# Five of the eight input tiles of a convolution layer multiplied as float32r halves

## The chip, the cores and the metric

The kernel runs on the eight cores of one Trainium2 chip, one program on all of them. Each core works out 64 of the 512 tokens and everything that these need of the tokens before them, so no core waits for another. The time is that of the slowest core in microseconds (us) on the device. Three runs gave 361.94 to 362.41 us, median 362.06.

## The reference

Two layers on x (512 tokens, 1024 channels, float32). Layer 0 is a causal Conformer convolution, layer 1 windowed attention; each is followed by a squared-ReLU MLP of width 4096, and each branch begins with an RMS norm. What this case touches is the first half of layer 0:

```python
h = rms_norm(x, norm_g)
u = h @ w_in + b_in                      # 1024 -> 2048
a, gate = jnp.split(u, 2, axis=-1)
u = a * jax.nn.sigmoid(gate)
u = depthwise_causal_conv(u, dw, width=31) + dw_b
u = jax.nn.silu(layer_norm(u, ln_g, ln_b))
return u @ w_out + b_out
```

## The kernel before

Channels lie on the 128 partitions and tokens along the free axis: 192 token columns (W), and 222 (WU) ahead of the convolution, which looks 30 tokens back. The weights are cut in 85 chunks of 1 MB, 128 x 2048 floats each. SyncE fetches them in order into a ring of places, a chunk as soon as the one that held its place has been used. Chunks 0 to 7 are `w_in`, 8 to 11 the output projection, 12 to 27 and 28 to 43 the first MLP up and down, the rest is layer 1.

**The input tiles.** A loop over m = 0 to 7 makes 128 channels of the gate and the same 128 of the value from chunk m: on TensorE `plain_tile` twice, each eight plain float32 matmuls of 222 columns over the eight channel blocks of the operand. The product with 1/rms, `R` ("rstd"), comes only when a bank is read. Behind tile m stands `conv_taps(m - 2)`, the depthwise convolution of the tile two back: 32 small matmuls with diagonal blocks ("diag") against four copies of the gated tile, each shifted by one token and stacked on the partitions ("stack"). I call tile m and the tap group behind it slot m.

**Between the engines**, for tile m: VectorE scales the gate (`gate_scaled`), ScalarE takes its sigmoid ("gate"), GpSimd masks it (`gate_masked`), VectorE scales the value and multiplies the two (`u_done`; the tile is "glu"), four DMAs copy it into the stack, and TensorE may run its taps. VectorE then adds a bias to the taps' output ("conv", `conv_tile`). GpSimd builds the diagonals of tile m + 1 behind the mask of tile m; they go into a ring of three, so they wait for the taps of tile m - 2. GpSimd also adds up the first four convolution tiles ("conv_first_sum"); TensorE turns this sum into a first mean (L474) between tile 6 and taps 4. With it GpSimd subtracts four times (L1105), and VectorE's convolution tile 4 waits for that (L898). Tile 7's gate stands behind that on VectorE. The layer norm's sums follow (L480 to L492), eight matmuls that fill a pause, and the output projection.

**Order of DMAs.** ScalarE issues all four shifted copies of a tile behind its sigmoid. SyncE issues weight chunks 0 to 3 at the start and then waits for the stack of tile m to land before it issues one more (`BEHIND_STACK`), so that copies don't queue behind a megabyte.

**Halves.** The first MLP (chunks 12 to 43) is multiplied in float32r: each float32 is the sum of a high and a low part. ScalarE copies a chunk to float32r ("w_hi", L672), VectorE subtracts that from the chunk in two pieces ("w_lo", L845), and the operand has its two parts side by side. TensorE multiplies the high weights with both parts in one matmul of 384 columns, left half high and right half low, and the low weights with the high part in one of 192 (`split_product`, L419 and L421). ScalarE copies the right half out of the bank and VectorE adds it to the left.

## Time and profile before

| what | us |
|---|---|
| median of three runs | 362.06 |
| the profiled execution, whole | 362.15 |
| its span on the slowest core (core 6) | 360.4 |
| spans of the eight cores | 358.4 to 360.4 |
| TensorE busy | 342.3 (95%) |
| VectorE busy | 165.3 (46%) |
| ScalarE busy | 131.0 (36%) |
| GpSimd busy | 81.7 (23%) |
| input tiles and convolution, from tile 2 to the layer norm, 24.7 to 90 us | 65.3 |

The span goes from the first to the last instruction of a core. The granted TensorE clock is 0.998 to 1.000 of full speed on all cores. Busy shares are means over stages with different limits: in the stretch of the input tiles VectorE is busy 15.5 of 65.3 us and ScalarE 10.0.

### The profile page before, as it was taken

To read this page: it belongs to the slowest core of one execution; us is meant where nothing else is said; L and a number is where in the kernel's file an instruction comes from. 1 tells how busy PE (TensorE), PEld (TensorE's weight loads), DVE (VectorE), ACT (ScalarE), POOL (GpSimd) and SP (SyncE) were. 2 spreads that over 40 slices of the span, in tenths; PEclk is the share of its full clock that TensorE was granted. 3 is DMA by queue.
4 is the path that set the end of the run, shared out by engine and by line. 5 is a ranking of instruction groups with operands and counts; after the bars stand their busy time and mean duration, and the time that the engine had idled before them with its cause. 6 is when DMAs were issued, how large, how long until landed. Compare 5 with 4: busy or idle time off the path is not lost.

```text
span 360.4 us, 5889 instructions; the slowest of 8 cores (358.4 to 360.4 us)
## 1 busy us (share of the span) xinstructions
PE 342.3 (95%) x2428; PEld 279.6 (78%) x2428; DVE 165.3 (46%) x274; ACT 131.0 (36%) x222; POOL 81.7 (23%) x91
## 2 busy tenths in 40 slices
PE   2899999999999999999999999999998889999995
PEld 2798888887998999999999999999963633333331
DVE  1353211123565899889895756575227700101000
ACT  2121000025644666665765464634123611311000
POOL 0045333336200487434446000000010000000000
PEclk9999999999999999999999999999999999999999
DMA  6945956646996799999999547585999999999971
GB/s 118 344 156 154 242 175 186 192 151 176 309 336 259 266 306 336 337 343 349 254 348 345 187 194 264 192 270 187 338 332 319 350 341 343 346 345 346 336 261 29
DMA packets 20091, 96.06 MB, mean 267 GB/s; under 512 B 2352, under 2 KB 8416, under 8 KB 9312
## 3 DMA queue, kind: packets, MB, share of 16 engines
q1 hardware_dynamic: 13936, 90.85, 75.3%
q10 hardware_dynamic: 6096, 4.81, 5.6%
q8 instruction: 19, 0.31, 0.4%
q14 instruction: 8, 0.07, 0.1%
q0 software_dynamic: 32, 0.02, 0.0%
HBM read 91.78 MB, written 0.29 MB: 255 GB/s over the span
## 4 chain that ended last, share of the span: by engine, by line
PE 88%; DVE 5%; DMA 3%; ACT 2%; issue 1%; SPq 0%; DVEq 0%
PE bank L419 27%; PE bank L397 19%; PE bank L430 18%; PE bank L421 12%; PE bank L442 6%; DMA w_raw_in_hi<-in_w_all 3%; DVE w_lo L845 1%; ACT w_hi L672 1%; PE bank L592 1%; PE bank L636 1%; DVE probs L1028 1%; PE bank L610 1%; DVE k_root L981 0%; DVE ln_rstd L917 0%; DVE operand L930 0%
## 5 line engine op out<-in xcount | busy, mean ns | idle before, releaser
L845 DVE TENSOR_TENSOR w_lo<-w_raw,w_hi 128x1024 fp32r<-128x1024 f32 x64 | 80.1, 1278 | 24.8 <-ACT w_hi L672 24.7
L419 PE MATMUL bank<-operand,w_hi 128*128 128x384 f32 x256 | 73.9, 363 | 0.7 <-DVE operand L930 0.7
L419 PE MATMUL bank<-hidden,w_hi 128*128 128x384 f32 x256 | 73.5, 360 | 0.0
L672 ACT ACTIVATE w_hi<-w_raw 128x2048 fp32r<-128x2048 f32 x32 | 61.1, 1910 | 17.4 <-PE bank L421 17.3
L421 PE MATMUL bank<-hidden,w_lo 128*128 128x192 f32 x256 | 64.3, 251 | 0.0
L421 PE MATMUL bank<-operand,w_lo 128*128 128x192 f32 x256 | 63.9, 250 | 0.0
L421 PEld LDWEIGHTS bank<-hidden,w_lo 128*128 128x128 f32 x256 | 49.0, 191 | 0.0
L421 PEld LDWEIGHTS bank<-operand,w_lo 128*128 128x128 f32 x256 | 48.8, 191 | 0.0
L419 PEld LDWEIGHTS bank<-operand,w_hi 128*128 128x128 f32 x256 | 48.0, 187 | 0.9 <-DVE operand L930 0.9
L419 PEld LDWEIGHTS bank<-hidden,w_hi 128*128 128x128 f32 x256 | 48.1, 188 | 0.0
L1120 POOL TENSOR_TENSOR hidden<-relu_squared,hidden 128x192 fp32r<-128x192 f32 x32 | 33.3, 1048 | 59.7 <-ACT hidden L727 59.7
L397 PE MATMUL bank<-operand_in,w_raw_in_hi 128*128 128x222 f32 x96 | 22.7, 399 | 8.0 <-DMA w_raw_in_hi<-in_w_all 8.0
L397 PEld LDWEIGHTS bank<-operand_in,w_raw_in_hi 128*128 128x128 f32 x96 | 20.5, 219 | 9.6 <-DMA w_raw_in_hi<-in_w_all 8.6
L1071 POOL TENSOR_TENSOR diag<-tap_columns,consts 128x1024 f32<-128x1024 f32 x8 | 15.3, 1912 | 32.7 <-DMA consts<-in_consts 17.6
L442 PE MATMUL bank<-stack,diag 128*32 128x192 f32 x512 | 22.3, 327 | 0.0
L397 PE MATMUL bank<-conv,w_raw 128*128 128x192 f32 x128 | 21.0, 327 | 0.9 <-ACT conv L713 0.9
L397 PEld LDWEIGHTS bank<-conv,w_raw 128*128 128x128 f32 x128 | 20.7, 190 | 1.2 <-issue 1.1
L687 ACT ACTIVATE gate<-gate_scaled,params 128x222 f32<-128x222 f32 x8 | 3.8, 480 | 45.1 <-DVE gate_scaled L874 28.3
L442 PEld LDWEIGHTS bank<-stack,diag 128*32 128x32 f32 x512 | 15.9, 110 | 5.5 <-issue 1.8
L743 ACT ACTIVATE right_half<-bank 128x192 f32<-128x192 f32 x32 | 10.5, 330 | 25.3 <-PE bank L421 23.2
L397 PE MATMUL bank<-operand_in,w_raw_in_lo 128*128 128x222 f32 x96 | 18.7, 352 | 0.0
L397 PEld LDWEIGHTS bank<-operand_in,w_raw_in_lo 128*128 128x128 f32 x96 | 17.9, 189 | 0.6 <-issue 0.6
(181 smaller groups left out, 370.4 us busy)
## 6 DMA issues: line engine op xcount, KB each, us to landing
w_raw<-in_w_all SPq DMA_DIRECT2D x65, 1024.0 KB, 11.5
w_raw_in_lo<-in_w_all SPq DMA_DIRECT2D x9, 1024.0 KB, 16.2
w_raw_in_hi<-in_w_all SPq DMA_DIRECT2D x8, 1024.0 KB, 14.3
stack<-glu ACTq DMA_DIRECT2D x32, 110.0 KB, 3.5
w_raw_in_residual<-in_w_all SPq DMA_DIRECT2D x2, 1024.0 KB, 23.0
w_raw_in_hi<-in_w_all SPq DMA_DIRECT2D x4, 256.0 KB, 8.9
residual<-in_x_t SPq DMA_DIRECT2D x4, 222.0 KB, 7.6
squares<-bias_scratch ACTq DMA_DIRECT2D x2, 384.0 KB, 13.7
```

What stands on the lines that cost most here:

```text
L397: return pe.matmul(bank[:, 0:width], raw_pair(c)[:, k, j * P:(j + 1) * P], operand, start=start, stop=stop)
L419: pe.matmul(bank[:, 0:2 * W], wh[:, kk, js], operand.rearrange("p h t -> p (h t)"), start=start, stop=False)
L421: return pe.matmul(bank[:, 0:W], wl[:, kk, js], operand[:, 0, :], start=False, stop=stop)
L430: mm = pe.matmul(bank[h * OWN:(h + 1) * OWN, :], operand[:, k, :], wide[:, kk, h * 512:(h + 1) * 512], start=k == 0, stop=k == last)
L442: mm = pe.matmul(PS[4 + m % 2][q * QUARTER:(q + 1) * QUARTER, 0:W], DG[m % STACK_RING][:, g, q, :], STACK[m % STACK_RING][:, q, SHIFTS * g ...
L592: mm = pe.matmul(PS[j // 2][:, (j % 2) * (W + 1):(j % 2) * (W + 1) + W], QZ[:, j, :], KD[:, j // 4, :], start=False, stop=j % 2 == 1)
L672: act.activation(hi_of(c)[:], raw(c)[:], ACT.Copy).then_inc(w_hi_done, 1)
L687: act.activation(SG[:], TG[:], ACT.Sigmoid, bias=par("b_in", KT + m)).then_inc(gate_done, 1)
L743: act.activation(C[t % 2][:], PS[t % 4][:, W:2 * W], ACT.Copy).then_inc(half_out, 1)
L845: ins = dve.tensor_tensor(out=lo_of(c)[:, cols], in0=raw(c)[:, cols], in1=hi_of(c)[:, cols].bitcast(F32), op=ALU.subtract)
L1071: pool.tensor_tensor(out=DG[m % STACK_RING][:].rearrange("p g q c -> p (g q) c"), in0=DW[:, m * GROUPS * SHIFTS:(m + 1) * GROUPS * SHIFTS] ...
L1120: pool.tensor_tensor(out=H[:, t, 1, :], in0=V[t % 2][:], in1=H[:, t, 0, :].bitcast(F32), op=ALU.subtract).then_inc(h_lo, 1)
```

## The change

Tiles 0 to 2 stay plain. For tiles 3 to 7 both the operand and the chunk are cut in float32r halves, and TensorE runs `split_tile`: eight pairs of matmuls of 444 and 222 columns for each half of the tile. ScalarE makes the operand's high halves behind its squares, VectorE the low ones ahead of the reciprocal of the norm. Chunks 3 to 7 are split during tiles 1 to 5 (`SPLIT_AT`): ScalarE in two pieces, one on either side of its shifted copies, VectorE behind the tile's glu. The right halves of the banks are copied by ScalarE and added by VectorE (`right_half`, `scaled`). ScalarE issues two of the four shifted copies and SyncE the other two; SyncE's for tile m + 1 stand ahead of its wait for the stack of tile m. One more chunk is fetched at the start, and the ring's places are dealt out anew (the operand's plain form and some small buffers move in memory too).

On ScalarE, tiles 2 and 3 of the kernel before ("w_raw" is a chunk as it landed, numbers behind a name are buffers):

```order
L687 ACTIVATE gate<-gate_scaled,params 128x222
L336 DMA stack_101<-glu_98 32x4x220 x4
L687 ACTIVATE gate<-gate_scaled,params 128x222
L336 DMA stack_99<-glu_96 32x4x220 x4
L687 ACTIVATE gate<-gate_scaled,params 128x222
```

and with the change:

```order
L721 ACTIVATE gate<-gate_scaled,params 128x222
L698 ACTIVATE w_hi_66<-w_raw_50 128x1024
L343 DMA stack_115<-glu_112 32x4x220 x2
L698 ACTIVATE w_hi_66<-w_raw_50 128x1024
L732 ACTIVATE gate_right_half<-bank 128x222
L721 ACTIVATE gate<-gate_scaled,params 128x222
L732 ACTIVATE value_right_half<-bank 128x222
L698 ACTIVATE w_hi_70<-w_raw_51 128x1024
L343 DMA stack_113<-glu_110 32x4x220 x2
L698 ACTIVATE w_hi_70<-w_raw_51 128x1024
```

The copies went from four to two, with a piece of a chunk's high part on either side of them, and the sigmoid has a right half's copy before and after it.

On VectorE, from glu of tile 2 to glu of tile 3 before:

```order
L886 SCALAR_TENSOR_TENSOR glu_98<-value_scaled,params,gate_masked 128x222
L892 TENSOR_SCALAR conv<-bank,params 128x192
L874 TENSOR_TENSOR gate_scaled<-bank,rstd 128x222
L879 TENSOR_TENSOR value_scaled<-bank,rstd 128x222
L886 SCALAR_TENSOR_TENSOR glu_96<-value_scaled,params,gate_masked 128x222
```

and with the change, one instruction further:

```order
L947 SCALAR_TENSOR_TENSOR glu_112<-value_scaled,params,gate_masked 128x222 [waits value_scaled,gate_masked]
L894 TENSOR_TENSOR w_lo_67<-w_raw_50,w_hi_66 128x1024 [waits w_hi_done] x2
L953 TENSOR_SCALAR conv<-bank,params 128x192 [waits pe_conv]
L930 TENSOR_TENSOR gate_scaled<-bank,gate_right_half 128x222 [waits gate_right,gate_done,tile_mm]
L931 TENSOR_TENSOR gate_scaled<-gate_scaled,rstd 128x222 [waits dve_step]
L930 TENSOR_TENSOR value_scaled<-bank,value_right_half 128x222 [waits value_right,u_done,tile_mm]
L931 TENSOR_TENSOR value_scaled<-value_scaled,rstd 128x222 [waits dve_step]
L947 SCALAR_TENSOR_TENSOR glu_110<-value_scaled,params,gate_masked 128x222 [waits stack_landed0,value_scaled,gate_masked]
L894 TENSOR_TENSOR w_lo_71<-w_raw_51,w_hi_70 128x1024 [waits w_hi_done] x2
```

Chunk 4's low part ("w_lo_67") now stands between glu of tile 2 and the convolution's eviction, and so ahead of everything for tile 3; scaling is two instructions for each half.

The diff, without the memory layout, the rest of the dealing of places and the semaphores' declarations:

```diff
--- before.py
+++ after.py
@@ -57,6 +57,11 @@
 
 RAW_RING = 11
 SPLIT_RING = 3
+
+
+PLAIN_IN = 3
+SPLIT = list(range(PLAIN_IN, C_OUT)) + list(range(C_UP0, C_KV))
+NTH_SPLIT = {c: n for n, c in enumerate(SPLIT)}
 EXTRA = 2
 
 _cols = dict(conv_g=KT, b_in=2 * KT, dw_b=KT, ln_g=KT, ln_b=KT, b_out=KT, attn_g=KT,
@@ -79,7 +84,8 @@
 
 
 FIRST_PARTS = 4
-FIRST_CHUNKS = 4
+SPLIT_AT = {1: 3, 2: 4, 3: 5, 4: 6, 5: 7}
+FIRST_CHUNKS = 5
 BEHIND_STACK = (1, 1, 1, 1, 1, 1, 0, 1)
 
 
@@ -88,28 +94,18 @@
 
 def places():
 
-    free = [(s, None) for s in first_raw] + [(s, None) for s in range(RAW_RING)]
+    first = [(RAW_RING + 2 + n, None) for n in range(PLAIN_IN)] + [(s, None) for s in range(RAW_RING)]
+    n_first = len(first)
+    released = list(range(PLAIN_IN, C_OUT + 2)) + [C_UP0, C_OUT + 2, C_UP0 + 1, C_OUT + 3] + list(range(C_UP0 + 2, C_KV))
...
...
@@ -316,13 +323,13 @@
                 eng.wait_ge(w_landed[PLACE[c]], 16 * LANDED[c])
 
         def hi_of(c):
-            return WH[(c - C_UP0) % SPLIT_RING]
+            return WH[NTH_SPLIT[c] % SPLIT_RING]
 
         def lo_of(c):
-            return WL[(c - C_UP0) % SPLIT_RING]
+            return WL[NTH_SPLIT[c] % SPLIT_RING]
 
         def split_of(c):
-            return w_split[(c - C_UP0) % SPLIT_RING], (c - C_UP0) // SPLIT_RING + 1
+            return w_split[NTH_SPLIT[c] % SPLIT_RING], NTH_SPLIT[c] // SPLIT_RING + 1
 
         def stacked(m):
             return stack_landed[m % STACK_RING], 16 * SHIFTS * (m // STACK_RING + 1)
@@ -375,7 +382,10 @@
             for c in range(2, FIRST_CHUNKS):
                 chunk(c)
             c = FIRST_CHUNKS
+            shifted_copies(sp, 0, range(SHIFTS // 2, SHIFTS))
             for m in range(KT):
+                if m + 1 < KT:
+                    shifted_copies(sp, m + 1, range(SHIFTS // 2, SHIFTS))
                 sp.wait_ge(*stacked(m))
                 for _ in range(BEHIND_STACK[m]):
                     chunk(c)
@@ -416,9 +426,15 @@
                 view = "p (k n) -> p k n"
                 wh, wl = hi_of(c)[:].rearrange(view, k=KT), lo_of(c)[:].rearrange(view, k=KT)
                 js = slice(j * P, (j + 1) * P)
-                pe.matmul(bank[:, 0:2 * W], wh[:, kk, js], operand.rearrange("p h t -> p (h t)"), start=start,
+                width = operand.shape[2]
+                pe.matmul(bank[:, 0:2 * width], wh[:, kk, js], operand.rearrange("p h t -> p (h t)"), start=start,
                           stop=False)
-                return pe.matmul(bank[:, 0:W], wl[:, kk, js], operand[:, 0, :], start=False, stop=stop)
+                return pe.matmul(bank[:, 0:width], wl[:, kk, js], operand[:, 0, :], start=False, stop=stop)
+
+            def split_tile(c, j, bank, operands):
+                for k in range(KT):
+                    mm = split_product(bank, c, j, k, operands[k], k == 0, k == KT - 1)
+                mm.then_inc(tile_mm, 1)
 
             def rows_product(c, bank, k0, operand, last):
 
@@ -458,13 +474,23 @@
                     pe.wait_ge(sq_sum, 1)
                     pe.matmul(PS[7][:, 0:WU], ONES, SQ[:, 0, :], start=True, stop=True).then_inc(stat_mm, 1)
                     continue
-                landed(pe, c)
+                if m < PLAIN_IN:
+                    landed(pe, c)
+                else:
+                    pe.wait_ge(*split_of(c))
+                    pe.wait_ge(ain_lo, KT)
                 if m >= 2:
                     pe.wait_ge(gate_scaled, m - 1)
-                plain_tile(c, 1, gate, AC, WU)
+                if m < PLAIN_IN:
+                    plain_tile(c, 1, gate, AC, WU)
+                else:
+                    split_tile(c, 1, gate, [t[:] for t in AIN])
                 if m >= 2:
                     pe.wait_ge(value_scaled, m - 1)
-                plain_tile(c, 0, value, AC, WU)
+                if m < PLAIN_IN:
+                    plain_tile(c, 0, value, AC, WU)
+                else:
+                    split_tile(c, 0, value, [t[:] for t in AIN])
                 if m == 1:
                     pe.wait_ge(bias_landed, 32)
                     pe.matmul(PS[6][0:HEADS, 0:WINDOW], RELB[:], OHOT[:], start=True, stop=True).then_inc(bias_mm, 1)
@@ -659,23 +685,31 @@
             act.dma_start(PAR[:], params).then_inc(params_landed, 16)
             act.preload_act_table(ACT.Sqrt)
 
+            def hi_part(c, part, parts):
+                n = NTH_SPLIT[c]
+                if part == 0:
+                    landed(act, c)
+                    if 0 < n < SPLIT_RING:
+
+                        act.wait_ge(tile_mm, used(n))
+                    elif n >= SPLIT_RING:
+                        act.wait_ge(tile_mm, used(SPLIT[n - SPLIT_RING]))
+                cols = slice(part * CHUNK // parts, (part + 1) * CHUNK // parts)
+                ins = act.activation(hi_of(c)[:, cols], raw(c)[:, cols], ACT.Copy)
+                if part == parts - 1:
+                    ins.then_inc(w_hi_done, 1)
+
             def hi_of_chunk(c):
-                if c >= C_KV:
-                    return
-                landed(act, c)
-                n = c - C_UP0
-                if n < SPLIT_RING:
-
-                    act.wait_ge(tile_mm, used(2 * n + 1))
-                else:
-                    act.wait_ge(tile_mm, used(c - SPLIT_RING))
-                act.activation(hi_of(c)[:], raw(c)[:], ACT.Copy).then_inc(w_hi_done, 1)
+                if c < C_KV:
+                    hi_part(c, 0, 1)
 
             for k in range(KT):
                 if k % (KT // FIRST_PARTS) == 0:
                     act.wait_ge(x_landed[k // (KT // FIRST_PARTS)], 16)
                 act.activation(SQ[:, k, :], XIN[:, k, :], ACT.Square).then_inc(sq_done, 1)
             act.wait_ge(params_landed, 16)
+            for k in range(KT):
+                act.activation(AIN[k][:, 0, :], XIN[:, k, :], ACT.Identity, scale=par("conv_g", k)).then_inc(ain_hi, 1)
             act.wait_ge(stat_mm, 1)
             act.activation(R[:], PS[7][:, 0:WU], ACT.Sqrt, scale=1.0 / D, bias=par("eps")).then_inc(root_done, 1)
             act.preload_act_table(ACT.Sigmoid)
@@ -690,9 +724,24 @@
                 act.wait_ge(yc_done, m + 1)
                 act.activation(SQ[:, m, 0:W], Y[:, m, :], ACT.Square).then_inc(ysq_done, 1)
 
+            def right_half(m, j, dst, free, done):
+                act.wait_ge(tile_mm, 2 * m + 1 + j)
+                if m > PLAIN_IN:
+                    act.wait_ge(free, m)
+                bank = PS[2 * (m % 2) + 1 - j]
+                act.activation(dst[:], bank[:, WU:2 * WU], ACT.Copy).then_inc(done, 1)
+
             for m in range(KT):
+                if m >= PLAIN_IN:
+                    right_half(m, 0, CG, gate_scaled, gate_right)
                 gate(m)
-                shifted_copies(act, m, range(SHIFTS))
+                if m >= PLAIN_IN:
+                    right_half(m, 1, CV, value_scaled, value_right)
+                if m in SPLIT_AT:
+                    hi_part(SPLIT_AT[m], 0, 2)
+                shifted_copies(act, m, range(SHIFTS // 2))
+                if m in SPLIT_AT:
+                    hi_part(SPLIT_AT[m], 1, 2)
                 if m == LN_FIRST + LAG:
                     act.wait_ge(mean_mm, 1)
                     act.activation(MU[:], PS[6][:, 0:W], ACT.Copy, scale=1.0 / (LN_FIRST * P)).then_inc(mean_done, 1)
@@ -841,11 +890,11 @@
                 if c >= C_KV:
                     return
                 cols = slice(part * CHUNK // parts, (part + 1) * CHUNK // parts)
-                dve.wait_ge(w_hi_done, c - C_UP0 + 1)
+                dve.wait_ge(w_hi_done, NTH_SPLIT[c] + 1)
                 ins = dve.tensor_tensor(out=lo_of(c)[:, cols], in0=raw(c)[:, cols],
                                         in1=hi_of(c)[:, cols].bitcast(F32), op=ALU.subtract)
                 if part == parts - 1:
-                    ins.then_inc(w_split[(c - C_UP0) % SPLIT_RING], 1)
+                    ins.then_inc(w_split[NTH_SPLIT[c] % SPLIT_RING], 1)
 
             dve.memset(ONES, 1.0).then_inc(ones_ready, 1)
             for s in range(U_RING):
@@ -863,21 +912,33 @@
                 if width > 1:
                     step(dve, ins)
             ins.then_inc(sq_sum, 1)
+            for k in range(KT):
+                dve.wait_ge(ain_hi, k + 1)
+                dve.scalar_tensor_tensor(out=AIN[k][:, 1, :], in0=XIN[:, k, :], scalar=par("conv_g", k),
+                                         in1=AIN[k][:, 0, :].bitcast(F32), op0=ALU.mult,
+                                         op1=ALU.subtract).then_inc(ain_lo, 1)
             dve.wait_ge(root_done, 1)
             step(dve, dve.reciprocal(R[:], R[:]))
             dve.sem_inc(r_done, 1)
+
+            def scaled(m, j, dst, right, right_done, done):
+                bank = PS[2 * (m % 2) + 1 - j]
+                if m < PLAIN_IN:
+                    dve.tensor_tensor(out=dst[:], in0=bank[:, 0:WU], in1=R[:], op=ALU.mult).then_inc(done, 1)
+                    return
+                dve.wait_ge(right_done, m - PLAIN_IN + 1)
+                step(dve, dve.tensor_tensor(out=dst[:], in0=bank[:, 0:WU], in1=right[:], op=ALU.add))
+                dve.tensor_tensor(out=dst[:], in0=dst[:], in1=R[:], op=ALU.mult).then_inc(done, 1)
 
             def gated(m):
                 dve.wait_ge(tile_mm, 2 * m + 1 if m else 2)
                 if m:
                     dve.wait_ge(gate_done, m)
-                dve.tensor_tensor(out=TG[:], in0=PS[2 * (m % 2) + 1][:, 0:WU], in1=R[:],
-                                  op=ALU.mult).then_inc(gate_scaled, 1)
+                scaled(m, 0, TG, CG, gate_right, gate_scaled)
                 dve.wait_ge(tile_mm, 2 * m + 2)
                 if m:
                     dve.wait_ge(u_done, m)
-                dve.tensor_tensor(out=VS[:], in0=PS[2 * (m % 2)][:, 0:WU], in1=R[:],
-                                  op=ALU.mult).then_inc(value_scaled, 1)
+                scaled(m, 1, VS, CV, value_right, value_scaled)
                 dve.wait_ge(gate_masked, m + 1)
                 dve.wait_ge(value_scaled, m + 1)
                 if m >= U_RING:
@@ -905,6 +966,8 @@
                     dve.wait_ge(bias_mm, 1)
                     dve.tensor_copy(RVT[:, WINDOW + 1:2 * WINDOW + 1],
                                     PS[6][0:HEADS, 0:WINDOW]).then_inc(rows_done, 1)
+                if m in SPLIT_AT:
+                    lo_of_chunk(SPLIT_AT[m])
                 if m >= LAG:
                     conv_tile(m - LAG)
             conv_tile(KT - 2)
```

## Rows read from the trace of the kernel before

**Rows 1.** The chain that ended last, whole span: start us, us, what.
```profile
33.72 6.21 PE bank L397 x32
...
66.77 0.33 PE bank L474 x2
...
76.05 5.34 PE bank L442 x128
81.38 1.17 PE bank L480 x6
82.56 2.74 PE bank L442 x64
...
259.34 5.22 PE bank L397 x32
```

**Rows 2.** Timeline of VectorE, first 115 us: start, us, engine, line, operation, names [idle before].
```profile
13.81 2.16 DVE L861 TENSOR_TENSOR squares<-squares 128x888 f32<-128x888 f32 x3
19.02 1.54 DVE L867 RECIPROCAL rstd<-rstd 128x222 f32<-128x222 f32 x1 [3.04 <-ACT rstd L680]
...
22.37 2.08 DVE L886 SCALAR_TENSOR_TENSOR glu<-value_scaled,params,gate_masked 128x222 f32<-128x222 f32 x1 [0.98 <-POOL gate_masked L1086]
...
34.62 2.08 DVE L886 SCALAR_TENSOR_TENSOR glu<-value_scaled,params,gate_masked 128x222 f32<-128x222 f32 x1 [3.21 <-POOL gate_masked L1086]
...
36.96 0.39 DVE L874 TENSOR_TENSOR gate_scaled<-bank,rstd 128x222 f32<-128x222 f32 x1
...
40.61 0.45 DVE L886 SCALAR_TENSOR_TENSOR glu<-value_scaled,params,gate_masked 128x222 f32<-128x222 f32 x1 [0.25 <-POOL gate_masked L1086]
...
100.46 2.36 DVE L845 TENSOR_TENSOR w_lo<-w_raw,w_hi 128x1024 fp32r<-128x1024 f32 x2
```

**Rows 3.** Timeline of GpSimd (POOL), first 115 us.
```profile
18.08 1.91 POOL L1071 TENSOR_TENSOR diag<-tap_columns,consts 128x1024 f32<-128x1024 f32 x1 [17.63 <-DMA consts<-in_consts]
21.68 0.65 POOL L1086 TENSOR_TENSOR gate_masked<-gate,consts 128x222 f32<-128x222 f32 x1 [1.69 <-ACT gate L687]
22.30 1.91 POOL L1071 TENSOR_TENSOR diag<-tap_columns,consts 128x1024 f32<-128x1024 f32 x1
...
42.78 1.91 POOL L1071 TENSOR_TENSOR diag<-tap_columns,consts 128x1024 f32<-128x1024 f32 x1 [2.20 <-PE bank L442]
...
71.82 2.23 POOL L1105 TENSOR_TENSOR conv<-conv,ln_first_mean 128x192 f32<-128x192 f32 x4
```

**Rows 4.** Timeline of ScalarE (ACT; ACTq issues DMAs), first 115 us.
```profile
46.33 0.48 ACT L687 ACTIVATE gate<-gate_scaled,params 128x222 f32<-128x222 f32 x1 [6.50 <-DVE gate_scaled L874]
49.88 4.24 ACTq L336 DMA_DIRECT2D stack<-glu  x4
...
77.05 2.53 ACTq L336 DMA_DIRECT2D stack<-glu  x4
...
97.86 1.89 ACT L672 ACTIVATE w_hi<-w_raw 128x2048 fp32r<-128x2048 f32 x1
```

**Rows 5.** Page, costliest groups, whole span: busy us, mean ns | idle before.
```profile
L845 DVE TENSOR_TENSOR w_lo<-w_raw,w_hi 128x1024 fp32r<-128x1024 f32 x64 | 80.1, 1278 | 24.8 <-ACT w_hi L672 24.7
L743 ACT ACTIVATE right_half<-bank 128x192 f32<-128x192 f32 x32 | 10.5, 330 | 25.3 <-PE bank L421 23.2
```

**Rows 6.** Timeline of TensorE, first split tile of the MLP.
```profile
111.42 0.36 PE L419 MATMUL bank<-operand,w_hi 128*128 128x384 f32 x1
...
114.86 0.36 PE L419 MATMUL bank<-operand,w_hi 128*128 128x384 f32 x1
```

**Rows 7.** Timeline of all engines in the MLP, 123 to 127 us.
```profile
123.62 1.23 DVE L845 TENSOR_TENSOR w_lo<-w_raw,w_hi 128x1024 fp32r<-128x1024 f32 x1 [0.33 <-ACT w_hi L672]
...
123.92 1.39 POOL L1120 TENSOR_TENSOR hidden<-relu_squared,hidden 128x192 fp32r<-128x192 f32 x1 [2.63 <-ACT hidden L727]
...
125.28 0.52 POOL L1129 TENSOR_TENSOR squares<-squares 128x192 f32<-128x192 f32 x1
```

**Rows 8.** Timeline of SyncE, the transfer issued once the last stack has landed.
```profile
82.40 0.43 SPq L383 DMA_DIRECT2D consts<-in_consts  x1
```

More of the change, by code:

```diff
@@ L111, in places @@
         if c < n_first:
-            s, b = free[c]
+            s, b = first[c]
         elif released:
@@ L166, in build @@
         base[0] = operand
-        AC = sb("operand_in", [P, KT, WU])
+        AIN = [sb(f"operand_in_split{k}", [P, 2, WU], F32R) for k in range(KT - 2)]
+        assert base[0] <= after_operand
         base[0] = operand
@@ L199, in build @@
         base[0] = region
+        base[0] = late_in_conv
+        AC = sb("operand_in", [P, KT, WU])
+        after_operand_in = base[0]
+        base[0] = region
+        MU = sb("ln_first_mean", [P, W])
+        DM = sb("ln_mean_rest", [P, W])
+        DM2 = sb("ln_mean_rest_squared", [P, W])
+        RL = sb("ln_rstd", [P, W])
+        assert base[0] >= after_operand_in
+        AIN += [sb(f"operand_in_split{k}", [P, 2, WU], F32R) for k in range(KT - 2, KT)]
+        CG, CV = sb("gate_right_half", [P, WU]), sb("value_right_half", [P, WU])
         Y = sb("conv", [P, KT, W])
@@ L363, in chunk @@
                     sp.wait_ge(xb_done, 1)
-                elif before is not None and C_UP0 <= before < C_KV and PLACE[c] < RAW_RING:
+                elif before in NTH_SPLIT and PLACE[c] < RAW_RING:
                     sp.wait_ge(*split_of(before))
```

21 lines of the change are left out of this document (4 added, 17 removed).

## The prediction

> **What bounds the kernel now.** I read the chain of waits first. From 33.72 us, where input tile 3 starts, to the end of the last convolution group (82.56 + 2.74 = 85.3 us) it is TensorE and nothing else: one slot is a tile of 6.21 us and a tap group of 2.74 us, 8.95 us in all [rows 1]. The sums, the layer norm and the output projection behind it hang on that end. So this stage pays for each us that TensorE saves, as long as nobody else becomes late. Then the timelines of the three other engines in the same stage, to see how late they are. VectorE has little to do: a product of 0.39 us for each half, a masked product "glu" of 0.45 us [rows 2]. ScalarE has one sigmoid of 0.48 us and the four shifted copies, whose issue holds it for 2.5 to 4.2 us [rows 4]. GpSimd masks the gate (0.65 us) and builds the next diagonals (1.91 us); from tile 3 on these wait for the taps two tiles back, as at 42.78 us [rows 3]. Everybody waits for TensorE.
>
> One row decides what follows. "glu" takes 0.45 us at 40.61, but 2.08 us at 22.37 and at 34.62 us [rows 2]. At 22.30 us a GpSimd diagonal product starts and runs 1.91 us [rows 3], and the glu that starts 0.07 us later ends when it ends. The same shows where VectorE starts first: at 123.62 us a weight half of 1.23 us runs, and the GpSimd product that starts inside it takes 1.39 us where its neighbour takes 0.52 [rows 7]. So a VectorE instruction with two operands in SBUF and a GpSimd product stand behind one another.
>
> **The change part by part.** *TensorE.* A plain tile of 222 columns is 16 matmuls in 6.21 us, 0.388 each [rows 1]. The split form is measured in the MLP at 192 columns: twelve pairs from 111.42 to 114.86 us, 0.287 a pair [rows 6], where a plain matmul of 192 columns costs 5.22 / 16 = 0.326 [rows 1]. No row has it at 444 + 222 columns. With all of a pair scaled by 222/192 it is 0.331; with only 90 columns added at the plain rate of 192 columns in four passes (0.326 / 768 = 0.42 ns) 0.325; scaled like the plain form (0.388 / 0.326) 0.341. I take 0.331: 5.3 us a tile, 0.9 less, 4.6 over five tiles; ends 3.8 and 5.0. A slot becomes 5.3 + 2.74 = 8.0 us.
>
> *The operand in halves.* ScalarE makes eight high halves between its squares and the root, for which it waits anyway. VectorE makes eight low halves between the sums (13.81 + 2.16 = 15.97 us) and the reciprocal at 19.02 [rows 2]. At about 0.37 us each they take 3.0 and end at 18.95, just in time, unless the first diagonals, which start at 18.08 us [rows 3], hold the last of them by 1.9 us. Bounds 0 and +1.9 on the start of everything below.
>
> *What VectorE and ScalarE gain as work.* For a tile of 3 and up each half needs its right half copied by ScalarE (0.33 us) [rows 5] and two VectorE instructions instead of one. And chunks 3 to 7 are split here: on ScalarE two pieces of half of 1.89 us, one ahead of the stack copies and one behind them [rows 4], then 2.36 us on VectorE [rows 2], ahead of the convolution's eviction and of the next tile's gate. By the order of instructions this is a loop: ScalarE's second piece stands behind the copies, which wait for this tile's glu; VectorE's low part waits for that piece; and the next tile's gate stands behind the low part. Once round, in us:
> copies issued, two of 2.5/4: 1.25; second high piece 1.0; low part 2.35; convolution out 0.4; gate added and scaled 0.8; sigmoid 0.5; mask 0.65 with its handoff 0.7; value scaled 0.4 and glu 0.45. That is 7.85, just inside the slot of 8.0.
> But with the diagonals it isn't. They follow the mask on GpSimd, and wait for taps two tiles back. I start at glu of tile 2, which ends at 36.7 us in the trace [rows 2]. Copies 37.95, high 38.95, low 41.3, convolution out 41.7, gate scaled 42.5, sigmoid 43.0, mask 43.7. The taps they need are done at 33.7 + 8.0 = 41.7. So the diagonals run at once, 43.7 to 45.6, and VectorE's value product and glu stand behind them: glu of tile 3 ends at 46.5. The loop is 9.8 us, and it stays in this state, because TensorE then waits for the split weights and its taps are always done early. Glu of tile 4: 56.3; of tile 5: 66.1.
>
> *Where that meets TensorE.* After glu 5 come copies, high, low of chunk 7 and the eviction of convolution tile 3: 66.1 + 5.0 = 71.1. Only then GpSimd can finish the first sum (0.65), for which TensorE's mean matmul stands ahead of taps 4 and of tile 7: it ran at 66.77 us before [rows 1] and now ends at 72.1. Taps 4 end at 74.85, tile 7 80.15, two tap groups 85.5, the three sums 86.65. The other chain, from taps 4: diagonals 1.9, four subtractions 2.25 [rows 3], VectorE's convolution tile 4 0.45, gate 0.8, sigmoid 0.5, right half, value and glu 1.6, is at 82.35; the copies landed 5.35 us after their first issue before (77.05 [rows 4] to 82.40 [rows 8]), and I take 4.1 with two fewer to issue: 86.45, just hidden. Last taps end at 89.4, 4.1 us later than 85.3. Behind that point the order is as before, so it shifts.
>
> *Queues.* SyncE now waits for the next tile's glu before each weight chunk. Chunk 4 is issued at the start; chunks 5 to 7 go out after glu 1 to 3, a whole tile ahead of their split. From chunk 8 on none is needed before 89 us. I cost it at nothing; were one late, it would be by a transfer of some 3 us.
>
> **A rule weighed.** The loop's worth turns on whether glu waits for the whole diagonal product. The rows say yes for glu (2.08 against 0.45), but the low parts have a mean of only 1.28 us over the kernel [rows 5] against 1.18 for one of an undisturbed pair [rows 2], so a cost of 0.1 per instruction could be read too. The Trainium skill, SBUF — State Buffer, "two separate sides", calls the pair of ports that the two engines share "an exclusive lock, not a bandwidth split": the one that starts first has it for its whole instruction. By that rule the loop is 9.8 us and the sum is +4.1; by the shared reading the loop is 7.9 and the first rival below is the result. The trace's 2.08 us agrees with the rule.
>
> **The sum.** The profiled execution took 362.15 us with a span of 360.4 on its slowest core, and the median shown is 362.06, so they are one. 362.15 + 4.1 = 366.2; with the low halves of the operand held at the start, 368.1. Whether they are held hangs on when the constants land, which sets the first diagonals' start [rows 3], and only the last two or three of the eight stand in their way; I take half: **367.0 us**. Its own bounds: copies that hold ScalarE as at 49.88 us (4.24 for four, 2.1 for two) [rows 4] add 0.85 each time round, 2.9 in all, 370; a loop of 9.1 instead of 9.8 gives 364.
>
> **The rivals.**
> *The lock doesn't bite* (value product and glu slip in ahead of the diagonals, or share): the loop is 7.9. Glu 5 ends at 60.3, convolution tile 3 is out at 65.3, mean matmul ends 66.3, taps 4 69.05, tile 7 and what follows 80.85, last taps 83.6: 1.7 us earlier, 360.4 us. For it: the MLP's means. Against it: the 2.08 us twice.
> *TensorE stays the bound throughout*, and the five tiles give their whole 4.6 us: 357.5. For it: all engines but TensorE are below 50% busy. Against it: VectorE and ScalarE would have to finish the loop well inside 8 us.
> *The split tiles aren't faster* at 444 columns (0.388 a pair): the change does not do what it says. The loop hides most of it; only tile 7 lies bare, 0.9 us, 367.1 to 369. Against it: 0.287 in the MLP.
> The side other than my forecast is the first two; their deciding point is whether mask 3 ends before the taps that the diagonals wait for, 43.7 against 41.7 us.
>
> **How the numbers follow.** Forecast 0.61 (its own range 364 to 370), no lock 0.15, TensorE bound throughout 0.10, split tiles not faster 0.05, in between (a loop near 8.7) 0.09. Within 0.2% (0.7 us) is about what a measurement of this kernel can't tell from no change. Faster: 0.15 + 0.10 + 0.02 = 0.27; slower: 0.61 + 0.05 = 0.66; the rest 0.07. The range goes from the first rival, 359.5, to 370.
>
> **What would show it.** Right: TensorE idle ahead of tiles 5 and 6 with VectorE's low part as releaser, and some 5 us idle ahead of the mean matmul released by GpSimd's first sum; glu or the value product at 1.9 to 2.3 us for tiles 3, 4, 5; a slot of about 9.8 us from gate to gate. A split pair at 0.33 us. Wrong: glu at 0.45 throughout with the diagonals starting after it (first rival), a slot of 8.0 (second), a pair of 0.388 (third), or a TensorE wait for a weight's landing in this stage, which I cost at nothing.

## The result and the profile after

The changed kernel took 373.02 us (median of nine runs, 370.9 to 373.8), the kernel before 362.3 us (ten runs beside it, 361.8 to 363.5). The ratio is 1.028 with a 95% interval of 1.026 to 1.030: slower by 10.7 us. I had forecast slower, but by 5 us: 367.0, with a range up to 370.0. The time lies outside the range. For the experiments e1 to e8 I give, in place of the time, the median span of the cores that ran at full clock (granted clock 0.978 and more), since the others were slower whatever the kernel: 359.1 us for the kernel before (30 cores; 359.4 on a second chip) and 368.8 for the changed one (84 cores).

The profiled execution took 373.81 us with a span of 372.0 on core 4, where the one before had 362.15 and 360.4. In the changed kernel L430 and L432 are the split matmuls, L458 the taps, L500 the mean matmul, L917 the operand's low halves, L894 the weights' low parts, L947 glu, L931 a scaling, L953 the convolution's eviction, L1134 the diagonals, L1163 the first sum.

Waits of TensorE, core 4: line <- releaser, us in total, times, longest us.

```profile
PE bank L430 <- DVE w_lo L894: 6.3, 4, 2.5
PE bank L500 <- POOL conv_first_sum L1163: 4.5, 1, 4.5
PE bank L458 <- issue: 1.1, 1, 1.1
```

The chain that gave [rows 1] held TensorE without a break here. Now TensorE idles 6.3 us for the low parts of the weights and 4.5 us for GpSimd's first sum, the two signs the prediction named. The other seven cores show the same two waits, 3.2 to 5.8 us and 4.2 to 5.9. The last taps end at 96.96 us where they ended at 85.3, 11.66 us later, and the two profiled executions are 11.66 us apart: the whole loss lies ahead of that point. Timeline of TensorE, same core, the rows on which it waited from tile 4 on, and the taps:

```profile
43.66 0.47 PE L430 MATMUL bank<-operand_in_split,w_hi 128*128 128x444 f32 x1 [0.69 <-DVE w_lo L894]
...
53.65 0.47 PE L430 MATMUL bank<-operand_in_split,w_hi 128*128 128x444 f32 x1 [1.99 <-DVE w_lo L894]
...
64.19 0.74 PE L430 MATMUL bank<-operand_in_split,w_hi 128*128 128x444 f32 x1 [2.53 <-DVE w_lo L894]
...
75.36 1.01 PE L500 MATMUL bank<-conv_first_sum,ones 128*128 128x192 f32 x2 [4.47 <-POOL conv_first_sum L1163]
76.30 5.07 PE L458 MATMUL bank<-stack,diag 128*32 128x192 f32 x64
...
86.47 5.41 PE L458 MATMUL bank<-stack,diag 128*32 128x192 f32 x128
...
94.15 2.81 PE L458 MATMUL bank<-stack,diag 128*32 128x192 f32 x64 [1.09 <-issue]
```

The taps at 76.30 take 5.07 us for 64 matmuls; those at 94.15 take 2.81 for the same 64, as before (2.74 in the chain of [rows 1]). The windows around them, same core (us; busy time and instructions of PE, PEld, DVE, ACT, POOL; granted clock; DMA share; GB/s):

```profile
65.00:70.00 5.00, 5.00 (x26) 4.72 (x26) 3.28 (x4) 1.67 (x3) 2.67 (x3) 0.77 0.27 111
70.00:75.30 5.30, 0.89 (x6) 0.60 (x4) 3.31 (x5) 1.30 (x2) 0.58 (x1) 0.89 0.91 198
75.30:81.40 6.10, 6.04 (x67) 3.58 (x68) 1.48 (x4) 1.05 (x3) 0.66 (x2) 0.54 0.57 148
81.40:86.50 5.10, 5.10 (x36) 4.71 (x37) 0.71 (x2) 0.36 (x1) 4.14 (x5) 1.00 0.70 209
```

The clock column reads 0.54 where the mean matmul and the slow taps run, close to the lower of TensorE's two levels (1.2 of 2.4 GHz). Ahead of it TensorE had been busy 0.89 us of 5.30. The Trainium skill, TensorE: Matmul & The Clock Gate, Part 1: The HAM clock gate, calls 1.2 GHz the state of an idle TensorE and 2.4 GHz that of a busy one; this trace agrees, with 5.07 us against 2.81.

Timeline of VectorE, same core:

```profile
16.18 4.62 DVE L917 SCALAR_TENSOR_TENSOR operand_in_split<-residual,params,operand_in_split 128x222 fp32r<-128x222 f32 x8
...
29.13 0.45 DVE L947 SCALAR_TENSOR_TENSOR glu<-value_scaled,params,gate_masked 128x222 f32<-128x222 f32 x1 [2.39 <-POOL gate_masked L1149]
...
32.22 2.69 DVE L894 TENSOR_TENSOR w_lo<-w_raw,w_hi 128x1024 fp32r<-128x1024 f32 x2 [2.46 <-ACT w_hi L698]
...
36.51 2.09 DVE L947 SCALAR_TENSOR_TENSOR glu<-value_scaled,params,gate_masked 128x222 f32<-128x222 f32 x1 [1.00 <-POOL gate_masked L1149]
...
45.97 2.07 DVE L931 TENSOR_TENSOR value_scaled<-value_scaled,rstd 128x222 f32<-128x222 f32 x1
48.13 0.45 DVE L947 SCALAR_TENSOR_TENSOR glu<-value_scaled,params,gate_masked 128x222 f32<-128x222 f32 x1
51.24 2.36 DVE L894 TENSOR_TENSOR w_lo<-w_raw,w_hi 128x1024 fp32r<-128x1024 f32 x2 [2.66 <-ACT w_hi L698]
53.51 0.41 DVE L953 TENSOR_SCALAR conv<-bank,params 128x192 f32<-128x192 f32 x1
...
56.17 2.07 DVE L931 TENSOR_TENSOR value_scaled<-value_scaled,rstd 128x222 f32<-128x222 f32 x1
...
66.69 2.06 DVE L931 TENSOR_TENSOR value_scaled<-value_scaled,rstd 128x222 f32<-128x222 f32 x1
```

GpSimd's diagonals of tile 3, same core:

```profile
45.88 1.91 POOL L1134 TENSOR_TENSOR diag<-tap_columns,consts 128x1024 f32<-128x1024 f32 x1
```

The value product of tiles 3, 4 and 5 takes 2.06 to 2.07 us instead of 0.39. It starts 0.09 us behind the diagonals (45.97 against 45.88) and ends 0.25 us after them, as glu did in [rows 2, 3]. The other half of the loop is the row at 51.24: VectorE stood 2.66 us before it, for ScalarE's high part. ScalarE had issued copies at that time:

```profile
48.61 1.49 ACTq L343 DMA_DIRECT2D stack<-glu  x2
50.15 1.06 ACT L698 ACTIVATE w_hi<-w_raw 128x1024 fp32r<-128x1024 f32 x1 [3.79 <-issue]
```

So glu of tile 3 ends at 48.58, the copies' issue at 50.10, the second high piece at 51.21, and the low part then. Glu ends at 38.60, 48.58, 58.78 and 69.29 us for tiles 2 to 5: once round takes 10.0, 10.2 and 10.5 us. The turn from glu 1 (29.58 us) to glu 2 takes 9.0 us; chunk 3's low part, at 32.22, stands in it.

### The profile page after: what moved, and what is told of

It reads as the page before. It is cut to its first block, busy times and chain, and to the rows that moved or that the text cites. A ratio compares the mean times of both kernels' runs of the same rounds, so it can differ in the third digit from the quotient of the medians.

```text
span 372.0 us, 5961 instructions; the slowest of 8 cores (368.0 to 372.0 us)
## 1 busy us (share of the span) xinstructions
PE 340.8 (92%) x2428; PEld 275.3 (74%) x2428; DVE 191.9 (52%) x302; ACT 146.4 (39%) x250; POOL 81.4 (22%) x91
## 4 chain that ended last, share of the span: by engine, by line
PE 70%; DVE 10%; issue 7%; ACT 4%; POOL 3%; DMA 3%; ACTq 1%; SPq 1%; POOLq 0%; DVEq 0%
PE bank L430 28%; PE bank L446 18%; PE bank L432 12%; PE bank L407 5%; PE bank L458 4%; DMA residual<-in_x_t 3%; DVE w_lo L894 2%; ACT w_hi L698 2%; POOL diag L1134 2%; DVE glu L947 1%; DVE operand_in_split L917 1%; ACTq L343 1%; POOL gate_masked L1149 1%; PE bank L618 1%; PE bank L662 1%
## 5 line engine op out<-in xcount | busy, mean ns | idle before, releaser
L894 DVE TENSOR_TENSOR w_lo<-w_raw,w_hi 128x1024 fp32r<-128x1024 f32 x74 | 92.5, 1278 | 37.8 <-ACT w_hi L698 37.8
L698 ACT ACTIVATE w_hi<-w_raw 128x2048 fp32r<-128x2048 f32 (+1 forms) x42 | 71.6, 1706 | 34.3 <-PE bank L432 17.3
L430 PE MATMUL bank<-operand,w_hi 128*128 128x384 f32 x256 | 73.9, 363 | 0.7 <-DVE operand L993 0.7
L430 PE MATMUL bank<-hidden,w_hi 128*128 128x384 f32 x256 | 73.5, 360 | 0.0
L432 PE MATMUL bank<-hidden,w_lo 128*128 128x192 f32 x256 | 64.3, 251 | 0.0
L432 PE MATMUL bank<-operand,w_lo 128*128 128x192 f32 x256 | 63.9, 250 | 0.0
L432 PEld LDWEIGHTS bank<-hidden,w_lo 128*128 128x128 f32 x256 | 49.0, 191 | 0.0
L432 PEld LDWEIGHTS bank<-operand,w_lo 128*128 128x128 f32 x256 | 48.8, 191 | 0.0
L430 PEld LDWEIGHTS bank<-operand,w_hi 128*128 128x128 f32 x256 | 48.0, 187 | 0.9 <-DVE operand L993 0.9
L430 PEld LDWEIGHTS bank<-hidden,w_hi 128*128 128x128 f32 x256 | 48.1, 188 | 0.0
L430 PE MATMUL bank<-operand_in_split,w_hi 128*128 128x444 f32 x80 | 27.2, 395 | 6.3 <-DVE w_lo L894 6.3
L458 PE MATMUL bank<-stack,diag 128*32 128x192 f32 x512 | 24.5, 350 | 2.0 <-issue 1.1
L458 PEld LDWEIGHTS bank<-stack,diag 128*32 128x32 f32 x512 | 17.7, 118 | 8.0 <-issue 3.8
L430 PEld LDWEIGHTS bank<-operand_in_split,w_hi 128*128 128x128 f32 x80 | 15.8, 198 | 9.3 <-DVE w_lo L894 7.8
L407 PE MATMUL bank<-operand_in,w_raw_in_hi 128*128 128x222 f32 x64 | 14.7, 386 | 7.7 <-DMA w_raw_in_hi<-in_w_all 7.7
L432 PE MATMUL bank<-operand_in_split,w_lo 128*128 128x222 f32 x80 | 21.7, 271 | 0.0
L1134 POOL TENSOR_TENSOR diag<-tap_columns,consts 128x1024 f32<-128x1024 f32 x8 | 15.6, 1945 | 22.3 <-DMA consts<-in_consts 17.6
L1114 DVE TENSOR_TENSOR hidden<-bank,relu 128x512 f32<-128x512 f32 x4 | 2.8, 692 | 32.8 <-ACT relu L867 32.8
```

The source lines that it names most:

```text
L407: return pe.matmul(bank[:, 0:width], raw_pair(c)[:, k, j * P:(j + 1) * P], operand, start=start, stop=stop)
L430: pe.matmul(bank[:, 0:2 * width], wh[:, kk, js], operand.rearrange("p h t -> p (h t)"), start=start, stop=False)
L432: return pe.matmul(bank[:, 0:width], wl[:, kk, js], operand[:, 0, :], start=False, stop=stop)
L458: mm = pe.matmul(PS[4 + m % 2][q * QUARTER:(q + 1) * QUARTER, 0:W], DG[m % STACK_RING][:, g, q, :], STACK[m % STACK_RING][:, q, SHIFTS * g ...
L698: ins = act.activation(hi_of(c)[:, cols], raw(c)[:, cols], ACT.Copy)
L894: ins = dve.tensor_tensor(out=lo_of(c)[:, cols], in0=raw(c)[:, cols], in1=hi_of(c)[:, cols].bitcast(F32), op=ALU.subtract)
```

## The experiments

The theory: the loop over four engines (glu, copies' issue, second high piece, low part, gate, diagonals, glu) sets the pace instead of TensorE; two of its links, the hold by the diagonals and the copies ahead of the high piece, each close it; and the clock falls where TensorE idles. The rivals: the split form itself pulls the clock down; SyncE's share of the copies, with the weight chunks behind them, is what costs; the end of the stage is set elsewhere.

Results of e1 to e8 are median spans and stand beside 368.8 us for the changed kernel and 359.1 for the one before; e9 to e12 are times, beside 362.28 us for the kernel before (24 runs).

**The diagonals behind glu** (e1)

```diff
 for m in range(KT):
     ...
     # mask of tile m
     if m + 1 < KT:
+        pool.wait_ge(u_done, m + 1)
         diagonals(m + 1)
```

> GpSimd waits for this tile's glu before it builds the next diagonals; nothing else changes. My theory (glu and the value product stand behind the whole diagonal product, 2.07 us instead of 0.4): glu at 0.45 us throughout, the loop from glu to glu falls from 10.0 to 10.5 us to about 8.3, the sum's mean matmul comes near 66 us instead of 75.4, and with it the clock stays up there: about 361 us. Rival 1 (the loss comes from the copies and chunks that SyncE issues, so from DMA): no change, 371 to 374 us. Rival 2 (the clock falls because float32r matmuls are dense, and this costs the time): the granted clock stays near 0.985 and the time above 368 us.

Measured: 360.4 us (16 cores), 8.4 less than the changed kernel. Core 0, VectorE's glu of tiles 3 and 4, and TensorE:

```profile
42.27 0.45 DVE L947 SCALAR_TENSOR_TENSOR glu<-value_scaled,params,gate_masked 128x222 f32<-128x222 f32 x1
...
50.84 0.45 DVE L947 SCALAR_TENSOR_TENSOR glu<-value_scaled,params,gate_masked 128x222 f32<-128x222 f32 x1
```

```profile
66.19 0.60 PE L500 MATMUL bank<-conv_first_sum,ones 128*128 128x192 f32 x2 [3.75 <-POOL conv_first_sum L1164]
66.73 4.42 PE L458 MATMUL bank<-stack,diag 128*32 128x192 f32 x64
```

All eight glu take 0.45 us and once round is 8.3 to 8.8 us. One line on GpSimd gives back most of the loss. What is left: TensorE still idles 3.75 us ahead of the mean matmul, and the taps behind it run at a fallen clock, 4.42 us (granted clock 0.67 from 66.1 to 71.2 us), where I had expected the clock to stay up.

**The first diagonals behind the operand's low halves** (e2)

```diff
+    pool.wait_ge(ain_lo, KT)
     diagonals(0)
```

> Only the first diagonals wait until the operand's eight low halves are made. My theory: the low halves take 3.0 us instead of 4.6, the reciprocal starts 1.7 us earlier, and everything in the loop with it: 371.2 us. Rival (the loop has slack at its start and absorbs it): 373 us, as with the change.

Measured: 368.2 us (28 cores, 362.2 to 370.2), 0.6 less where I expected 1.8, and too little to be told from no change. Core 3, VectorE and TensorE:

```profile
14.42 2.97 DVE L917 SCALAR_TENSOR_TENSOR operand_in_split<-residual,params,operand_in_split 128x222 fp32r<-128x222 f32 x8
```

```profile
72.17 1.01 PE L500 MATMUL bank<-conv_first_sum,ones 128*128 128x192 f32 x2 [5.79 <-POOL conv_first_sum L1164]
```

The eight take 2.97 us, the 3.0 of my estimate, so the 4.62 was the hold. The gain does travel: with the change, core 3 has the hold too, and its glu 5 ends at 67.95 us where here it ends at 66.25, 1.7 earlier, with the same wait for the first sum (5.8 and 5.79). But the hold is not on every core: in the changed kernel's profiled execution the eight take 4.62 us on cores 3, 4 and 7 and 2.96 or 2.97 on the other five. On four of these the first diagonals start behind the eight; on core 5 they start among them and are themselves held, 2.49 us for 1.91. 1.65 us on three cores of eight is 0.6 us on average, an estimate from one execution, and what the median gave.

**Filler work where TensorE idles** (e3)

```diff
+    if m == LN_FIRST + LAG:               # ahead of tile 6's wait
+        for _ in range(6):
+            pe.matmul(PS[7][:, 0:W], ONES, SQ[:, 0, 0:W], start=True, stop=True)
     ...
+    for _ in range(15):                   # ahead of the mean matmul's wait
+        pe.matmul(PS[7][:, 0:W], ONES, SQ[:, 0, 0:W], start=True, stop=True)
```

> Matmuls whose result nobody reads fill two of TensorE's idle stretches: 6 ahead of tile 6, 15 ahead of the mean matmul. My theory (the clock falls because TensorE idles): the granted clock is 1.0 in the mean matmul and taps 4, which take 0.35 and 2.74 us instead of 1.0 and 5.0: 2.9 us less, about 370 us. Rival (the clock falls because of the load of dense float32r matmuls): more load, so the clock stays at half or falls further, 373 us or more.

Measured: 367.1 us (18 cores), 1.7 less where I expected 2.9. Core 2, TensorE and its windows:

```profile
74.40 0.59 PE L505 MATMUL bank<-conv_first_sum,ones 128*128 128x192 f32 x2
74.92 2.81 PE L458 MATMUL bank<-stack,diag 128*32 128x192 f32 x64
```

```profile
65.00:70.00 5.00, 5.00 (x34) 4.81 (x34) 2.91 (x3) 1.22 (x3) 2.54 (x2) 1.00 0.08 24
70.00:75.00 5.00, 4.95 (x33) 4.43 (x35) 3.57 (x5) 1.57 (x3) 0.59 (x1) 1.00 1.10 276
75.00:80.00 5.00, 5.00 (x79) 4.15 (x80) 1.23 (x3) 0.69 (x3) 2.82 (x3) 1.00 0.41 82
```

With more work in the same stretch, the clock stays at 1.00 and the taps take 2.81 us. So idling took the clock, not the split form, which this kernel runs just as much. From the mean matmul to the end of the last taps this core takes 19.25 us, core 4 of the changed kernel 21.60: 2.35 of the 2.7 us that the slow mean matmul and taps had cost come back, and 0.3 go to a longer wait for the last stack (1.40 us for 1.09). The median gave 1.7; from so few cores I can't say what took the rest. The filler does not make the loop shorter.

**The convolution's eviction ahead of the low part** (e4)

```diff
+    conv_tile(m - LAG)
     if m in SPLIT_AT:
         lo_of_chunk(SPLIT_AT[m])
-    conv_tile(m - LAG)
```

> VectorE reads the taps' output before it makes the chunk's low part, instead of after it. The loop stays as it is. My theory: the first sum no longer waits for chunk 7's low part, so the mean matmul comes near 71 us and the clock is not lost; the gates of tiles 6 and 7 still stand behind the low part, so only part of it is kept: about 368.5 us. Rival (the mean's wait costs nothing, the last glu sets the end anyway): 372 to 373 us.

Measured: 367.1 us (10 cores), 1.7 less where I expected 4.5. Core 0, whose granted clock was 1.00 from 60 to 76 us:

```profile
67.42 0.59 PE L500 MATMUL bank<-conv_first_sum,ones 128*128 128x192 f32 x2 [0.37 <-POOL conv_first_sum L1163]
67.94 2.81 PE L458 MATMUL bank<-stack,diag 128*32 128x192 f32 x64
...
88.77 4.09 PE L458 MATMUL bank<-stack,diag 128*32 128x192 f32 x64 [3.71 <-issue]
```

The wait for the first sum is 0.37 us and its taps are fast, as expected. But the loop is as long as ever, glu 7 comes late, and the last taps wait 3.71 us for their stack and then run slow (granted clock 0.68): the gain moved to the end of the stage and was mostly lost there.

**All copies on ScalarE** (e5): `shifted_copies(act, m, range(SHIFTS))`, and SyncE's share removed.

> The change with all four shifted copies on ScalarE again, none on SyncE. My theory: ScalarE's second high piece stands behind four issues (2.5 to 3.3 us) instead of two (1.5), so the loop grows by 1.0 to 1.8 us each time round and the end comes 3 to 6 us later: 376 to 379 us. Rival (SyncE's share of the copies, or a weight chunk ahead of a copy in its queue, is what costs): 371 us or less.

Measured: 376.1 us (7 cores), 7.3 more, above the 3 to 6 that I expected. Core 0: TensorE waits 7.2 us for low parts and 7.0 for the first sum, and glu 3 to 5 end 11.2 to 11.5 us apart. SyncE's share isn't what costs; the copies that stay on ScalarE ahead of the high piece are, and more of them cost more.

**The copies' new order without split tiles** (e6, repeated as e12): the kernel before, with copies half on ScalarE and half on SyncE, the next tile's ahead of the stack's wait, and five weight chunks issued at the start.

> The kernel before with only the copies changed: two on ScalarE, two on SyncE, the next tile's ahead of the wait for this tile's stack, and five chunks fetched at the start. My theory: TensorE stays the bound, 361.5 to 362.5 us, and the last stack may land some tenths earlier. Rival (the new issue order delays weights or stacks): several us slower than before.

> The kernel before with only the copies changed, once more, since no undisturbed execution of it exists. My theory: TensorE stays the bound: 361.5 to 362.5 us. Rival (the new issue order costs by itself): over 364 us.

e6 left no core to compare (402.9 us beside 402.1). e12: 362.3 us (10 runs), ratio 1.000 (0.999 to 1.001). By itself this half of the change does not move the time: with plain tiles the copies' issue is hidden. It does make the first stack late: TensorE waits 0.2 to 2.0 us for it on seven of the eight cores, before 0.2 to 0.5 on three, and the median span of all cores is 359.65 us for 359.0. The slowest core doesn't show it.

**e1, e2 and e4 together** (e7, repeated as e9)

> The change with three of its waits moved: every diagonal product behind this tile's glu, the first one behind the operand's low halves, and the taps' output read before the low part. My theory: the three gains add where they don't overlap; loop near 8.2 us, mean matmul without a wait: 359 to 360.5 us. Rival (one of the others, a stack or a chunk, takes over): 361 to 364 us.

> The kernel with three waits moved once more (both diagonal orders, and the taps' output read before the low part), since only a few undisturbed spans exist of it: 355.6 and 357.6 us, where those of the kernel before have a median of 359.4. My theory (TensorE is the bound again and the five tiles keep most of their 5 us, less 1.4 us for the first and 1.4 for the last stack): 358 to 360 us. Rival (the loop is hidden, but the stacks take what the tiles give): 361.5 to 362.5 us.

e7 had two cores to read, 355.6 and 357.6 us. e9: **358.55 us** (358.0 to 361.3, 6 runs), ratio to the kernel before 0.991 (0.988 to 0.994). TensorE on core 0 of e9:

```profile
32.21 4.47 PE L458 MATMUL bank<-stack,diag 128*32 128x192 f32 x64 [3.11 <-DMA stack<-glu]
...
57.67 2.81 PE L458 MATMUL bank<-stack,diag 128*32 128x192 f32 x64
...
65.52 0.50 PE L500 MATMUL bank<-conv_first_sum,ones 128*128 128x192 f32 x2
65.94 2.81 PE L458 MATMUL bank<-stack,diag 128*32 128x192 f32 x64
73.88 5.41 PE L458 MATMUL bank<-stack,diag 128*32 128x192 f32 x128
...
81.60 2.81 PE L458 MATMUL bank<-stack,diag 128*32 128x192 f32 x64 [1.14 <-issue]
```

No wait for a low part, none for the first sum; a slot is 7.93 us (49.74 to 57.67), the 8.0 that the prediction gave TensorE alone. This core is the slowest of the slowest run (361.31 us): its first taps waited 3.11 us for their stack and ran slow. The taps that start at 65.94 here start at 61.2 to 63.0 on the other seven.

**Only the second high piece ahead of the copies** (e11), and with the three (e8)

```diff
+    # second high piece of the chunk
     shifted_copies(act, m, range(SHIFTS // 2))
-    # second high piece of the chunk
```

> As the run with three moved waits, and both high pieces of a chunk ahead of ScalarE's copies. My theory: the high part no longer waits for glu, the loop falls to about 6 us, below TensorE's slot of 8.0, so TensorE is the bound and keeps most of the 5.0 us that the five tiles save (1.0 each): 357 to 359 us. Rival (copies issued later by one piece, 1 us, so that the stacks land too late for the taps): 360 us or more, with TensorE waiting on a stack.

> The change with one thing moved: both high pieces of a chunk stand ahead of ScalarE's shifted copies; diagonals and everything else as in the change. My theory (what closes the loop is that the second piece waits for this tile's glu): the loop loses copies and piece, 2.5 us, and falls from 10.2 to 7.6 us although glu is still held by the diagonals; mean matmul near 66 us: 359.5 to 362 us. Rival (the lock alone makes the loss): glu at 2.1 us, 369 to 373 us.

e11 is the changed kernel with this one edit: 359.72 us (358.9 to 361.7, 7 runs), ratio to the kernel before 0.993 (0.991 to 0.996). VectorE on core 5:

```profile
35.06 2.09 DVE L947 SCALAR_TENSOR_TENSOR glu<-value_scaled,params,gate_masked 128x222 f32<-128x222 f32 x1 [0.99 <-POOL gate_masked L1149]
...
49.95 0.45 DVE L947 SCALAR_TENSOR_TENSOR glu<-value_scaled,params,gate_masked 128x222 f32<-128x222 f32 x1
50.84 4.00 DVE L894 TENSOR_TENSOR w_lo<-w_raw,w_hi 128x1024 fp32r<-128x1024 f32 x2 [0.44 <-ACT w_hi L698]
```

The low part now begins 0.44 us behind glu instead of 2.66. TensorE is late no more, so the diagonals wait for its taps again, and they hold the low part (4.00 us for 2.36) instead of the value product. That is harmless: it still ends inside TensorE's slot. Glu 3 to 5 are 7.7 and 7.9 us apart. In e8, with all four edits, the low part also took 3.9 to 4.3 us and its two readable cores, 355.7 and 359.7 us, show no gain over e7.

**The first stacks earlier** (e10): e9 with one weight chunk fewer at the start (`FIRST_CHUNKS = 4`, `BEHIND_STACK = (2, 1, 1, 1, 1, 1, 0, 1)`).

> The same three moved waits, and chunk 4 issued behind the first stack instead of at the start (two chunks go out behind it). My theory (the first stack lands late because a megabyte more stands ahead of SyncE's two copies): TensorE no longer waits 1.4 us for it, 357 to 358.5 us. Rival (chunk 4 now lands too late for its split at 33 us): TensorE waits for the low part ahead of tile 4, 360 us or more.

Measured: 362.6 us (10 runs), ratio to the kernel before 1.001 (0.999 to 1.002): the gain of e9 is gone. TensorE on core 0:

```profile
30.21 2.81 PE L458 MATMUL bank<-stack,diag 128*32 128x192 f32 x64
...
63.45 2.81 PE L458 MATMUL bank<-stack,diag 128*32 128x192 f32 x64
71.39 5.43 PE L458 MATMUL bank<-stack,diag 128*32 128x192 f32 x128
81.08 5.35 PE L458 MATMUL bank<-stack,diag 128*32 128x192 f32 x64 [3.10 <-issue]
```

The first high piece of chunk 4 on ScalarE, core 0 of e9 and then of e10:

```profile
30.62 1.04 ACT L698 ACTIVATE w_hi<-w_raw 128x1024 fp32r<-128x1024 f32 x1
```

```profile
35.90 1.06 ACT L698 ACTIVATE w_hi<-w_raw 128x1024 fp32r<-128x1024 f32 x1 [3.94 <-DMA w_raw<-in_w_all]
```

TensorE waits for the first stack on no core any more (in e9 on six of eight, 0.2 to 3.1 us), as the theory had it. But the rival named the cause that decides: chunk 4 lands too late for its split. ScalarE waits for it on all eight cores, 1.7 to 4.5 us, where in e9 the piece follows the sigmoid at once. It does not cost where the rival put it, ahead of tile 4: the low part is just in time there, and only cores 0 and 5 wait for a low part at all, up to 1.0 us. It costs in the loop, which here takes about as long as TensorE's slot (7.7 to 8.4 us a turn from glu 3 on, on core 0) and so never makes up what it lost. Glu 7 ends at 74.4 us, in e9 at 72.9 (medians of the eight cores). The last stack is late by as much: TensorE waits 1.8 to 3.1 us for it (e9: 1.1 to 2.1), and on six cores the last taps then run slow, 4.0 to 5.35 us.

## Why the prediction was wrong

The mechanism was the one forecast, at the place forecast; its size was not, and at the start two missing terms cancelled by luck. Every step from glu 2 to the last taps, on core 4, in us:

| step | forecast | measured | more |
|---|---|---|---|
| end of glu 2 | 36.7 | 38.6 | 1.9 |
| three times round | 29.4 | 30.7 | 1.3 |
| glu 5 to convolution tile 3 out | 5.0 | 5.35 | 0.35 |
| first sum and mean matmul | 1.0 | 1.73 | 0.7 |
| taps 4 | 2.75 | 5.0 | 2.25 |
| tile 7 to the end of the last taps | 14.55 | 15.6 | 1.05 |
| end of the last taps | 89.4 | 96.96 | 7.55 |

- *The split pair*: right. Tile 7's sixteen pairs run 81.4 to 86.5, some 0.315 us a pair (estimate 0.331); third rival out. The slot of e9, 7.93 us, shows TensorE's part of the sum right.
- *The start, up to glu 2*: the step that took half of the hold failed, and two terms were missing. On core 4 the low halves were held whole, 4.62 us for eight where e2 without the hold has 2.97, so the reciprocal starts at 20.72 us, before at 19.02: 1.7 more. The text argued that only the last two or three stand in the way of the diagonals, but one instruction held is enough for the whole of it. Then two copies fewer stand ahead of tile 1's sigmoid, and glu 0 to glu 1 takes 3.44 us, before 5.36: 1.9 less. And the sum began the loop at glu 2, a turn too late, though chunk 3 is split in tile 1: glu 1 to glu 2 takes 9.02 us, before 6.89, 2.1 more. These two nearly cancel. That glu 2 came out 1.9 late, the bound given for the hold, is luck.
- *The loop*: right in cause (e1 gives back 8.4 of the 9.7 us, e11 more than the whole loss), 0.2 to 0.7 us short each time round. Two copies hold ScalarE 1.5 us, not 1.25, and the handoffs that the sum left out make the rest. The range had covered this term.
- *Taps 4 and the mean matmul*: the step with the largest single error, and the one not thought of. I forecast some 5 us of idle TensorE and then priced what follows at the full clock. It ran at 0.54: 5.0 us for 2.75, and 1.01 for 0.59 or less. e3 shows that it is the idling.
- *Stack 7*: "just hidden" failed. It was issued at 89.17 and landed at 94.12, 4.95 us, where I took 4.1 for having two fewer to issue. With copies issued by two engines at once the last still lands late; before it was 5.35 us [rows 4, 8]. TensorE waited 1.09 us. e9 and e11 have the same wait, 1.14 and 1.19.
- *Queues*: right for the weights: in this stretch TensorE waited for none to land. The first stack is late, though, which the text didn't price: TensorE waited 0.9 us for it. Here that is hidden, as tile 3 then waits 1.1 us for its low part; e9 and e10 show what it is worth and what moving a chunk for it costs.

The lines for the start: glu 1 on VectorE and the copies of tile 0 on ScalarE before (core 6), and those copies with the change (core 4):

```profile
29.36 0.45 DVE L886 SCALAR_TENSOR_TENSOR glu<-value_scaled,params,gate_masked 128x222 f32<-128x222 f32 x1 [4.31 <-POOL gate_masked L1086]
```

```profile
24.48 3.52 ACTq L336 DMA_DIRECT2D stack<-glu  x4
```

```profile
26.17 1.60 ACTq L343 DMA_DIRECT2D stack<-glu  x2
```

Three figures of the prediction don't come out of its own terms. Copies at 0.85 us more a turn are 2.6 over three turns, 3.4 with the stretch behind glu 5, not 2.9; a loop 0.7 shorter gives 364.9, not 364; and the range starts at 359.5 where the first rival's sum is 360.4. None of them brings the measured time into the range. The comparison in [rows 7] is between two different products; the slowed one takes 0.59 us at its shortest (L1120), so the reading stands.

The first rival's mechanism (the lock doesn't bite) is what e1 makes by force, with a loop of 8.3 to 8.8 us, and the second's (TensorE the bound throughout, 357.5) is nearly what e9 does, at 358.55. Both are orders of this same work, not this kernel: what decided was mask against taps, as said (mask 3 ends at 45.9 us, the taps at 43.0), and e11 shows a second lever that the prediction listed but didn't weigh, the high piece's place behind the copies.

Open: how often the hold at the start falls on a core, of which only one execution tells, and the last 0.7 us between what core 2 of e3 gained and the median.
